# Expert stage with the gate and up products one tile ahead of the down product, and three queue changes

**Profile.** The page is one execution under the profiler, slowest core; times in us unless marked ns, Lnnn a source line. Parts: engine busy times, 40 slices in busy tenths (PEclk is TensorE's granted clock), DMA queues, the critical chain, the costliest instruction groups (busy, mean ns, idle before and its releaser), DMA issues.

```text
span 732.8 us, 9174 instructions
## 1 busy us (share of the span) xinstructions
PE 604.8 (83%) x3069; PEld 333.7 (46%) x3070; DVE 265.1 (36%) x574; ACT 110.4 (15%) x289; POOL 26.9 (4%) x29
## 2 busy tenths in 40 slices
PE   0768998898999999999996377899999996769930
PEld 0434554454555555555444134464645463435510
DVE  1200104686475655432274411132323231213226
ACT  3101112233222222100023000001010100001002
POOL 1000000000000000000000300000000000000027
PEclk9988999999999999999999788899999999999985
DMA  8999730002535351901939679999999999999225
GB/s 329 404 405 418 293 114 1 0 0 115 228 117 211 136 206 57 400 27 53 328 140 369 263 274 383 384 378 379 376 380 389 384 388 383 373 373 396 68 83 190
DMA packets 36783, 186.76 MB, mean 255 GB/s; under 512 B 6062, under 2 KB 6602, under 8 KB 25356
## 3 DMA queue, kind: packets, MB, share of 16 engines
q1 hardware_dynamic: 33036, 172.16, 61.6%
q10 hardware_dynamic: 1984, 7.86, 2.6%
q0 software_dynamic: 1728, 6.29, 2.4%
HBM read 168.30 MB, written 18.01 MB: 254 GB/s over the span
## 4 chain that ended last, share of the span: by engine, by line
PE 64%; DMA 13%; SPq 7%; DVE 5%; issue 4%; ACT 3%; POOL 2%; DVEq 1%; POOLq 0%; ACTq 0%
PE bank L952 14%; PE bank L817 11%; PE bank L966 7%; PE bank L886 6%; DMA big<-in_w_exp_up 5%; DMA big<-in_w_in 3%; DMA big<-in_w_mod 3%; PE bank L871 3%; PE bank L873 3%; PE bank L680 2%; PE bank L651 2%; PE bank L789 2%; PE bank L682 2%; SPq L550 2%; PE bank L839 2%
## 5 line engine op out<-in xcount | busy, mean ns | idle before, releaser
L952 PE MATMUL bank<-big,work 128*64 128x256 f32 x1280 | 153.3, 401 | 26.7 <-DMA big<-in_w_exp_up 13.5
L952 PEld LDWEIGHTS bank<-big,work 128*64 128x64 f32 x1280 | 102.3, 145 | 83.3 <-issue 42.7
L817 PE MATMUL bank<-hT,big 128*128 128x384 f32 x256 | 87.0, 488 | 1.7 <-ACT big L1461 1.7
L966 PE MATMUL bank<-big,work 128*64 128x512 f32 x320 | 73.1, 598 | 13.1 <-ACT work L1534 13.1
L817 PEld LDWEIGHTS bank<-hT,big 128*128 128x128 f32 x256 | 47.7, 190 | 36.1 <-ACT big L1461 3.6
L1332 DVE COPY hT<-bank 128x512 f32<-128x512 f32 x20 | 13.8, 692 | 102.1 <-PE bank L966 102.1
L966 PEld LDWEIGHTS bank<-big,work 128*64 128x64 f32 x320 | 22.2, 136 | 51.1 <-issue 38.5
L1321 DVE TENSOR_SCALAR work<-work 128x256 f32<-128x256 f32 x20 | 5.9, 294 | 101.6 <-ACT work L1531 101.6
L886 PE MATMUL bank<-big 128*128 128x512 f32 x96 | 41.4, 592 | 0.0
L1165 DVE RECIPROCAL big<-big 128x384 f32<-128x384 f32 x16 | 40.9, 2553 | 1.2
L1323 DVE RECIPROCAL work<-work 128x256 f32<-128x256 f32 x20 | 35.1, 1753 | 1.7 <-issue 0.4
(11 more groups left out here) (203 smaller groups left out, 610.1 us busy)
## 6 DMA issues: line engine op xcount, KB each, us to landing
big<-in_w_exp_gate SPq DMA_DIRECT2D x16, 2048.0 KB, 22.5
big<-in_w_exp_up SPq DMA_DIRECT2D x16, 2048.0 KB, 26.9
big<-in_w_exp_down SPq DMA_DIRECT2D x16, 2048.0 KB, 27.2
big<-in_w_mod SPq DMA_DIRECT2D x12, 2048.0 KB, 13.1
big<-in_w_in SPq DMA_DIRECT2D x4, 2048.0 KB, 17.7
slots<-yTt ACTq DMA_DIRECT2D x3, 2048.0 KB, 28.4
slots<-hT SPq DMA_DIRECT2D x40, 128.0 KB, 22.6
work<-slots SPq DMA_DIRECT2D x38, 128.0 KB
```

What stands on the lines that cost most here:

```text
L817: i = mm(bank[:, 0:NTOK], w[:, k, c0:c0 + P], hT[:, k, :], start=(k == 0), stop=(k == KC - 1))
L952: i = mm(B[4 * w][SLOTS * g:SLOTS * (g + 1), 0:256], xeT[:, k % 4, k // 4, :], wgu[:, w, k, g * 256:(g + 1) * 256], start=(k == 0), stop=( ...
L966: i = mm(B[1][SLOTS * g:SLOTS * (g + 1), :], actT[:, f % 2, f // 2, :], wdn[:, f, g * 512:(g + 1) * 512], start=(f == 0), stop=(f == 3))
```

**Timings so far.**

| what | value |
|---|---|
| time, median of 3 runs | 734.17 us (733.68 to 735.48) |
| profiled execution, its own time | 734.61 us |
| its span in the trace | 732.8 us |
| TensorE busy | 604.8 us (83%) |
| VectorE, ScalarE busy | 265.1 us (36%), 110.4 us (15%) |
| moved by DMA | 186.76 MB, mean 255 GB/s |
| 30 to 57 us: TensorE busy, DMA rate | 15.37 us, 408 GB/s |
| 440 to 500 us: the same | 51.31 us, 381 GB/s |
| 500 to 580 us: the same | 76.29 us, 385 GB/s |
| 580 to 655 us: the same | 55.15 us, 383 GB/s |
| 655 to 705 us: the same | 46.38 us, 195 GB/s |

**Reference program.**

```python
e_top_l, e_top_i = lax.top_k(e_sel, TOP_K_EXPERTS)      # 2 experts of the token's best group
combine = jnp.sum(jax.nn.one_hot(expert_idx, N_EXPERTS) * e_w[..., None], axis=1)
a = jnp.einsum('nd,edf->nef', t, w_gate)                # w_gate, w_up: 16 x 1024 x 512
u = jnp.einsum('nd,edf->nef', t, w_up)
act = jax.nn.silu(a) * u * combine[..., None]
y = jnp.einsum('nef,efd->nd', act, w_down)              # w_down: 16 x 512 x 1024
```

**Modification.** Four things are changed. TensorE makes the gate product of a tile, transposes the activation of the tile before, makes the up product, and then the down product of the tile before. SyncE issues gate and up of expert e+3, then down of e+2. Results are stored from ScalarE's queue, out of one buffer where there were four, and VectorE and ScalarE run plain loops over tiles. At the start, the two later token tiles are loaded ahead of the modulation weights, `tokw 1` waits for the first modulation quarter alone and is issued ahead of the small loads, and the zeros are issued by SyncE behind the ninth ring load. Parts that only rename or move are left out here.

```diff
-    s = ["vecT"] + [f"xT{t}" for t in range(NT)] + ["mod0", "modT"]
+    s = ["vecT"] + [f"xT{t}" for t in range(NT)] + ["mod0 q0", "mod0", "modT"]
...
-        used = {("mod0", q): "mod0" for q in range(4)}
+        used = {("mod0", q): "mod0" for q in range(1, 4)}
+        used[("mod0", 0)] = "mod0 q0"
...
+            for q in range(2):
+                sp.dma_start(x_sb[:, 1 + q, :], a["x_sample"][0, q * P:(q + 1) * P, :]).then_inc(d_x[1 + q], 16)
             for q in range(4):
-                if q < 2:
-                    sp.dma_start(x_sb[:, 1 + q, :], a["x_sample"][0, q * P:(q + 1) * P, :]).then_inc(d_x[1 + q], 16)
                 sp.dma_start(rpiece(("mod0", q), 2048), wmod[:, 2 * q:2 * q + 2, 0:2048]).then_inc(d_ring[q], 16)
...
                 sp.dma_start(tokw0[:, k0:k1, :], win[:, k0:k1, 0:TOKW]).then_inc(d_tokw[q], 16)
+            load(("tokw", 1))
...
-            load(("tokw", 1))
...
             for key in order[6:9]:
                 load(key)
+
+            sp.wait_ge(zero_done, 4)
+            parts = SLOT_ROWS // P
+            cuts = [parts * q // 4 for q in range(5)]
+            for q in range(4):
+                sp.dma_start(slots[cuts[q] * P:cuts[q + 1] * P, :].rearrange("(c p) n -> p c n", p=P),
+                             yTt[:, 0:D].unsqueeze(1).to_broadcast([P, cuts[q + 1] - cuts[q], D])).then_inc(d_rows, 16)
...
             load_rows(rows(first), first, tiles, 1)
-            load_down(2, 2)
...
-            def store(T2, row, buf, done):
-
-                sp.wait_ge(t_ye, T2)
-                for g in range(2):
-                    sp.dma_start(slots[bass.ds(row, SLOTS), g * 512:(g + 1) * 512], ye[SLOTS * g:SLOTS * (g + 1), buf, :]).then_inc(done, 16)
-
-            def results(e, s, first, tiles):
-                store(sp.snap(first + 2), rows(first), s, d_y0[s])
-                with sp.If(tiles > 1):
-                    store(sp.snap(first + 3), rows(first + 1), ESLOTS, d_ymore)
-                    with sp.If(tiles > 2):
-                        with sp.Fori(2, tiles) as j:
-                            row = rows(first + j)
-                            load_tile(row, s, 1, d_xmore)
-                            store(sp.snap(first + j + 2), row, ESLOTS, d_ymore)
 
             def expert(e, s):
                 first, tiles = routed(sp, e)
                 next_first, next_tiles = routed(sp, e + ESLOTS)
                 next_row, last = rows(next_first), sp.snap(first + tiles)
 
-                def refill():
-
-                    load_rows(next_row, next_first, next_tiles, s)
-                    load_gate(e + ESLOTS, s)
-                    load_up(e + ESLOTS, s)
-
-                with sp.If(tiles < 3):
-                    sp.wait_ge(t_u, last)
-                    refill()
-                results(e, s, first, tiles)
                 with sp.If(tiles > 2):
-                    refill()
-                load_down(e + ESLOTS, s)
+                    with sp.Fori(2, tiles) as j:
+                        row = rows(first + j)
+                        sp.wait_ge(t_xeTp, sp.snap(first + j))
+                        load_tile(row, s, 1, d_xmore)
+                sp.wait_ge(t_u, last)
+                load_rows(next_row, next_first, next_tiles, s)
+                load_gate(e + ESLOTS, s)
+                load_up(e + ESLOTS, s)
+                next_down(e, s, first)
+
+            def next_down(e, s, first):
+
+                sp.wait_ge(t_ye, sp.snap(first + 2))
+                load_down(e + ESLOTS - 1, (s + 2) % ESLOTS)
...
             expert(NE - ESLOTS - 1, (NE - ESLOTS - 1) % ESLOTS)
-            results(NE - 3, (NE - 3) % ESLOTS, *routed(sp, NE - 3))
-
+            first, tiles = routed(sp, NE - 3)
+            next_down(NE - 3, (NE - 3) % ESLOTS, first)
+            more_rows(NE - 3, (NE - 3) % ESLOTS)
+            sp.wait_ge(t_y, sp.snap(first + tiles))
             for r in range(2):
                 sp.dma_start(g5[:, r, :], modd[r:r + 1, 3 * D:4 * D].to_broadcast([P, D])).then_inc(d_g5, 16)
-            results(NE - 2, (NE - 2) % ESLOTS, *routed(sp, NE - 2))
-            results(NE - 1, (NE - 1) % ESLOTS, *routed(sp, NE - 1))
+            more_rows(NE - 2, (NE - 2) % ESLOTS)
+            more_rows(NE - 1, (NE - 1) % ESLOTS)
...
             pe.wait_ge(*V.at("vec out"))
-            modulation(0, B[7]).then_inc(*PE.mark("mod0"))
+            modulation(0, B[7], [0]).then_inc(*PE.mark("mod0 q0"))
+            modulation(0, B[7], [1, 2, 3]).then_inc(*PE.mark("mod0"))
...
-            def tile(T1, s, weights_in, between):
+            def gate_up(T1, s, weights_in, prior=True):
                 wgu = big[:, 3 * s * PIECE:(3 * s + 2) * PIECE].rearrange("p (w k n) -> p w k n", w=2, k=KC)
-                wdn = piece(3 * s + 2).rearrange("p (k n) -> p k n", n=D)
-
-                pe.wait_ge(t_xeTs, T1)
-                pe.wait_ge(d_gu[s], weights_in[0])
-                for w in range(2):
+
+                def half(w):
                     for k in range(KC):
                         for g in range(2):
                             i = mm(B[4 * w][SLOTS * g:SLOTS * (g + 1), 0:256], xeT[:, k % 4, k // 4, :], wgu[:, w, k, g * 256:(g + 1) * 256],
                                    start=(k == 0), stop=(k == KC - 1))
-                    i.then_inc(t_u if w else t_g, 1)
-                between()
-                pe.wait_ge(t_act, T1)
+                    return i
+
+                pe.wait_ge(t_xeTs, T1)
+                pe.wait_ge(d_gu[s], weights_in)
+                if prior:
+                    pe.wait_ge(t_act, pe.snap(T1 - 1))
+                half(0).then_inc(t_g, 1)
+                if prior:
+                    act_T()
+                half(1).then_inc(t_u, 1)
+
+            def act_T():
+
                 for q in range(2):
                     i = tr(B[3][:, q * P:(q + 1) * P], actv[:, q * P:(q + 1) * P], ident)
                 i.then_inc(t_aTp, 1)
 
-                pe.wait_ge(t_aTs, T1)
-                pe.wait_ge(d_dn[s], weights_in[1])
-                pe.wait_ge(t_ye, T1)
+            def down(after, s, weights_in):
+
+                wdn = piece(3 * s + 2).rearrange("p (k n) -> p k n", n=D)
+
+                pe.wait_ge(t_aTs, after)
+                pe.wait_ge(d_dn[s], weights_in)
+                pe.wait_ge(t_ye, after)
                 for f in range(4):
                     for g in range(2):
                         i = mm(B[1][SLOTS * g:SLOTS * (g + 1), :], actT[:, f % 2, f // 2, :], wdn[:, f, g * 512:(g + 1) * 512],
...
-                s_next = (s + 1) % ESLOTS
-                n_next = n_xg if s_next else times(n + 1, 64)
-
-                def next_expert():
-                    if not last:
-                        rows_T(s_next, 0, (d_xg[s_next], n_next))
-
-                def after_first():
-                    with pe.If(tiles > 1):
-                        rows_T(s, 1, (d_xg[s], n_xg))
-                    if not last:
-                        with pe.If(tiles < 2):
-                            next_expert()
-
-                def after_second():
-                    if not last:
-                        with pe.If(tiles < 3):
-                            next_expert()
-
-                tile(pe.snap(first + 1), s, (n_gu, n_dn), after_first)
+                s_next, s_prior = (s + 1) % ESLOTS, (s - 1) % ESLOTS
+                n_prior = n_dn if s else times(n - 1, 16)
+
+                def next_rows():
+                    n_next = n_xg if s_next else times(n + 1, 64)
+                    rows_T(s_next, 0, (d_xg[s_next], n_next))
+
                 with pe.If(tiles > 1):
-                    tile(pe.snap(first + 2), s, (n_gu, n_dn), after_second)
+                    rows_T(s, 1, (d_xg[s], n_xg))
+                if not last:
+                    with pe.If(tiles < 2):
+                        next_rows()
+                with pe.If(first > 0):
+                    down(pe.snap(first + 1), s_prior, n_prior)
+                with pe.If(tiles > 1):
+                    gate_up(pe.snap(first + 2), s, n_gu)
                     with pe.If(tiles > 2):
                         with pe.Fori(2, tiles) as j:
                             rows_T(s, 1, (d_xmore, pe.snap((more + j) * 32 - 32)))
-                            tile(pe.snap(first + j + 1), s, (n_gu, n_dn), lambda: None)
-                        next_expert()
-
+                            down(pe.snap(first + j), s, n_dn)
+                            gate_up(pe.snap(first + j + 1), s, n_gu)
+                    if not last:
+                        next_rows()
+                    down(pe.snap(first + tiles), s, n_dn)
+                if last:
+                    pe.wait_ge(t_act, pe.snap(first + tiles))
+                    act_T()
+                    down(pe.snap(first + tiles + 1), s, n_dn)
+                else:
+                    gate_up(pe.snap(first + tiles + 1), s_next, n_gu if s_next else times(n + 1, 32))
+
+            gate_up(1, 0, 32, prior=False)
...
```

(100 more changed lines are left out.)

**Predicted.** Two stretches bound the kernel: TensorE's wait for input weights at the start, and expert-stage transfers at about 383 GB/s until some 680 us. 734.2 - 8.7 (start) - 3.7 (expert stage) = 721.8, so 722 us, range 715 to 729.

**After the run.** New time over old: 1.0385, so slower.

The changed kernel took 763.8 us (762.5 to 767.8) against 733.9 us before: 1.0385 times as long, 95% interval 1.035 to 1.042. The forecast was 722 us. Times are medians of all runs, ratios and their intervals are of the fast runs alone, so the two can differ by some tenths of a percent.

The account below looks back on a forecast made before the run.

Parts of the forecast that it names:

- The start: Before the first token products: TensorE's one wait, for the second part of the token weights, goes; 8.7 us off.
- The expert part: In the expert stage's last chain: new order of loads and products, 5.4 - 3.65 + 2 = 3.7 us off.
- the last awaited up load one down load earlier: Start of the last expert chain: up load goes ahead of one 2 MB down load at 383 GB/s, about 5.4 us earlier.
- one down product still to do behind it: Last expert chain: the down product of the tile before remains to do after the up load, 3.65 us added.
- hidden hand-offs: Last four expert tiles: the new order hides hand-offs between products, 0.5 us a tile, 2 us off in four.
- The feared slowdown: Single result buffer: stores at 22.6 us would make each of 20 tiles some 24 us, kernel about 950; slower 0.06.

**Why the prediction was wrong.**

**The main cause was not in the prediction at all: TensorE's code.** The forecast was 722 us, 12 faster; the kernel became 30 us slower, 763.8 against 733.9. With its loop moved back to the old place in a block, by instructions that do nothing, it took 727.9 us. The changed program puts the first gate and up products ahead of the loop over experts, so the loop, of the same length to two instructions, begins 129 instructions later. There TensorE fetches the loop's code anew in each round: 54 blocks of 16 KB in the run instead of 19, 21 of them between 520 and 670 us where there were none. The blocks come through DMA engines that the expert weights keep full, and TensorE stands still meanwhile: 63 us of waits that no semaphore ended, single ones up to 8.4 us long, where the kernel before had 13 us of such waits.

Three shifts show that place is the cause. With 127 idle instructions near the start of the changed kernel, so that its loop lies 256 further than in the kernel before, a whole block, it took 727.9 us and fetched 20 blocks. With 256 instead of 127, so that the place in a block is the slow one again, it took 777.8 us and fetched 55; some 11 us of that are the time that the added instructions take at the start. And the kernel before, with the 127 instructions and nothing of the change, took 797.5 us in place of 736.5 on the same chip, and fetched 56. By length the loop touches seven blocks or eight. That seven stay and eight do not fits these five counts of blocks; it was argued from the length, and where in a block the loop begins was not measured. A sixth count does not fit by place alone: with the start of the change alone the loop lies where it lay before, yet 26 blocks were fetched, none of them from 520 to 670 us.

The Trainium skill, "Runtime: NRT & Kernel Launch", section "Instruction fetch mechanics", says that a branch to code outside the present window forces a fetch before execution goes on. The trace agrees in part: waits of up to 8.4 us stand before the row transposes at the head of an expert, right behind branches, but one of 4.94 us stands after 29 of the 32 matmuls of a gate product, where no branch is. The same section of the Trainium skill says that this memory "is only 2 cache lines" and that "there's no instruction cache that benefits from spatial locality"; the measurement differs, since the kernel before ran its loop of at least seven blocks from 520 to 670 us without one block for TensorE, and the measurement decides. The 2,048 instructions that the same section of the Trainium skill gives for TensorE would be eight blocks; by the count above a loop over eight was fetched anew here.

**The step that failed.** The prediction summed data transfers, products and hand-offs of the stage, and took for granted that the same products in another order cost the same to issue: TensorE's code stood in the sum at nothing, without a reason. In its place the runs showed 63 us of stops for issue where there had been 13, and about 36 us of time that came and went with the place of the loop (763.8 us, and 727.9 with the loop moved). The rows that could have warned were on the page before: 19 packets on the instruction queue for a whole program of about 5,050 instructions, each block fetched once, the loop's too.

**The start was right in size, its cause less sure.** The prediction took off 8.7 us, the one wait for the second part of the token weights. With the start of the change alone the kernel took 725.0 us where the kernel before took 736.5: 1.3% less by the ratio, interval 0.1 to 2.4%. The first token products no longer stop, the row transposes of the experts begin at 405.4 us and not at 416.7, and the gain lasted to the end. But the wait is not a fixed cost of the old order: in the trace of the kernel before with nothing but 127 idle instructions added it is absent too. How much of the gain comes from the new order of the loads is therefore not shown.

**The expert part was mis-sized: forecast 3.7 us, measured none.** Start and expert part together, with the loop in a good place, took 727.9 us; the start alone 725.0, with overlapping ranges, and in the profiled executions the expert part made the stage 4.8 us longer. The prediction had three terms: the last awaited up load one down load earlier, 5.4 us off; one down product still to do behind it, 3.65 us on; hidden hand-offs, 2 us off in four tiles. The up load ceased to be what the last chain hangs on. What the first term left out is the down load that now stands behind gate and up of the next expert: the last chain hangs on it, and it lands at 661.3 us, where the awaited up load of the start alone lands at 643.3 us. The waiting down product is in the chain as said, but 5.00 us long. The hand-offs are hidden, and a tile with nothing else in it takes 11.7 us; the 2 us did not come, because in most tiles 0.3 to 1.2 us of issue now stand open before the row transposes, and a tile took 12.2 us on average, as against 12.1 before.

**The feared slowdown did not happen.** The prediction named the single result buffer as the way to lose, if stores took 22.6 us as on SyncE's queue. On ScalarE's they took 7.2 us. VectorE did wait for them, 43.6 us in all; but in the kernel with the loop moved it waited 69.2 us, and that kernel was 36 us faster. What is left of the fear is small: at the end of that kernel TensorE waits 2.3 us for the last activation, which ScalarE handles behind the store of the tile before.

**What to carry to other kernels.**

Where a loop on one engine is some seven blocks of code long, as here, its place in the program can be part of its speed: count the instruction packets of the page against the length of the program, and look for long waits that end in "issue" in the middle of a run of matmuls. Before a reorder inside such a loop is judged, try the same program moved by half a block, or make the loop smaller; otherwise the shift is taken for the effect of the edit. And a load that is moved ahead moves another back: ask which one the last chain will hang on then.

**What the runs showed that was not expected.**

- 127 instructions that do nothing took 36 us off one kernel (763.8 to 727.9 us, not timed side by side) and put 61 us on the other (736.5 to 797.5 us, timed side by side). In the trace of the second the wait of 8.7 us at the start is gone too.
- A fetched block is cheap by itself and dear by its wait: while TensorE stood still for 4.94 us one packet moved, which took 1.3% of 16 engines in 6 us, about 1.2 us on one of them.
- The place is not all: with the start alone, the loop lies where it lay before, yet 26 blocks were fetched, 7 more, and the waits put down to issue were 23.0 us, not 13.2. From 520 to 670 us it fetched none. What displaced the code there stays open.
- An instruction that only waits for semaphores long reached (two in each here) is not free on TensorE: 127 took 13.4 us and 256 took 27.5 us, about 0.11 us each.
